# The feed-forward end of a decoder block: w_down blocks in the places of the last gate and up weights, sums on VectorE, stores on two queues

## What was changed

The places of w_down blocks 1 to 8 move from `yT` to the first half of `hT`, where the gate and up weights of pairs 18 and 19 were; their first loads wait for these pairs. The residual's quarters 0 and 1 take the second half of `hT` (after pairs 20 and 21), and quarters 2 and 3 go to `yT` (after the last up product). In each of the first three quarters, blocks 0 to 7 are done block by block and 8 to 10 tile by tile; in the last, 0 to 3 and 4 to 10. The add and the multiplication by `g_final` go from GpSimd to VectorE. Each tile's store is split: columns 0 to 1023 on SyncE's queue, 1024 to 2047 on GpSimd's. The first product of each bank waits for that bank alone, no longer for all of `actT`.

```diff
         def x2(dc):
-            return xflat[:, 4096 * dc:4096 * dc + 4096].rearrange("p (t c) -> p t c", c=512)
+            t = xflat[:, 4096 * (dc + 2):4096 * (dc + 3)] if dc < 2 else yf32[:, 4096 * (dc - 2):4096 * (dc - 1)]
+            return t.rearrange("p (t c) -> p t c", c=512)
 
         def wdslot(k):
             i = k % WD
-            t = spare[:, 1024:2048].bitcast(BF16) if i == 0 else yflat[:, (i - 1) * 2048:i * 2048]
+            t = spare[:, 1024:2048].bitcast(BF16) if i == 0 else hflat[:, (i - 1) * 2048:i * 2048]
...
         def f_sp(sp):
...
-                sp.wait_ge(f_up, 4 * (NPAIR - NSLOT + dc) + 4)
+                sp.wait_ge(f_up, 4 * (NPAIR - 2 + dc) + 4 if dc < 2 else 2 * NF)
                 sp.dma_start(out=x2(dc), in_=x1d[:, dc, :, :]).then_inc(f_x1[dc], 16)
...
             for tt in range(8):
-                sp.wait_ge(f_ot, tt + 1)
                 sp.wait_ge(f_oa, 2 * tt + 2)
-                for q in range(4):
-                    sp.dma_start(out=rows_of_tile(out, tt, q).rearrange("m (c d) -> m c d", d=512),
-                                 in_=xflat[32 * q:32 * q + 32, :].rearrange("p (c t d) -> p t c d", t=8, d=512)[:, tt]).then_inc(f_out, 16)
-            sp.wait_ge(f_out, 16 * 32)
+                store_half(sp, tt, 0, xflat[:, 8192:16384])
+            sp.wait_ge(f_outs[0], 16 * 32)
+            sp.wait_ge(f_outs[1], 16 * 32)
+
+        def store_half(eng, tt, half, t):
+            for q in range(4):
+                eng.dma_start(out=rows_of_tile(out, tt, q)[:, 1024 * half:1024 * half + 1024].rearrange("m (c d) -> m c d", d=512),
+                              in_=t[32 * q:32 * q + 32, :].rearrange("p (c t d) -> p t c d", t=8, d=512)[:, tt]).then_inc(f_outs[half], 16)
 
         def f_gps(pool):
...
             for k in range(44):
                 dc, fb = k // 11, k % 11
-                if k in (17, 28, 39):
-                    f_gps_sums(pool, dc - 1)
                 if k >= WD:
                     dcu, fbu = (k - WD) // 11, (k - WD) % 11
-                    if fbu == 10:
+                    if fbu >= 8:
                         pool.wait_ge(f_down, 8 * (dcu + 1))
                     else:
-                        pool.wait_ge(f_use, 10 * dcu + fbu + 1)
+                        pool.wait_ge(f_use, 8 * dcu + fbu + 1)
                 elif 0 < k:
-                    pool.wait_ge(f_up, 2 * NF)
+                    pool.wait_ge(f_up, 4 * (NPAIR - NSLOT + (k - 1) // 4) + 4)
                 pool.dma_start(out=wdslot(k), in_=wdv[:, fb * 4:(fb + 1) * 4, dc * 512:(dc + 1) * 512]).then_inc(late_w[k % WD], 16)
...
+            for tt in range(8):
+                pool.wait_ge(f_ot, tt + 1)
+                store_half(pool, tt, 1, yf32)
...
         def f_vec(dve):
...
+            def weigh(n):
+                dc, tt = n // 8, n % 8
+                x = x2(dc)[:, tt, :]
+                dve.wait_ge(f_gfin[dc % 2], 16 * (dc // 2 + 1))
+                dve.wait_ge(n_sq, n + 9)
+                dve.tensor_tensor(out=x, in0=x, in1=gfin[dc % 2], op=ALU.mult).then_inc(f_g, 1)
             for n in range(24):
                 dc, tt = n // 8, n % 8
+                x = x2(dc)[:, tt, :]
                 dve.wait_ge(f_down, n + 1)
                 if n >= 3:
                     dve.wait_ge(f_x2, n - 2)
                 dve.tensor_tensor(out=sg[n % 3][:], in0=ps[tt], in1=gt2[:, dc * 512:(dc + 1) * 512], op=ALU.mult).then_inc(f_tD, 1)
+                dve.wait_ge(f_x1[dc], 16)
+                dve.wait_ge(f_tD, n + 1)
+                dve.tensor_tensor(out=x, in0=x, in1=sg[n % 3][:], op=ALU.add).then_inc(f_x2, 1)
+                if n > 0:
+                    weigh(n - 1)
+            weigh(23)
...
             def bank_free(dc, tt):
-                if dc == 0:
-                    pe.wait_ge(f_act, 2 * NF)
+                if dc == 0 and tt < 4:
+                    pe.wait_ge(f_silu, 2 * NF - 3 + tt)
+                elif dc == 0:
+                    pe.wait_ge(f_act, 2 * NF - 7 + tt)
                 else:
                     pe.wait_ge(f_tD, 8 * (dc - 1) + tt + 1)
 
             for dc in range(4):
-                for fb in range(11 if dc < 3 else 2):
+                for fb in range(8 if dc < 3 else 4):
                     arrived_wd(11 * dc + fb)
-                    if fb in (0, 10):
+                    if fb == 0:
 
                         for tt in range(8):
-                            if fb == 0:
-                                bank_free(dc, tt)
+                            bank_free(dc, tt)
                             for fi in range(4):
                                 mm = down(dc, fb, fi, tt)
-                            if fb == 10:
-                                mm.then_inc(f_down, 1)
                     else:
                         for fi in range(4):
                             for tt in range(8):
                                 mm = down(dc, fb, fi, tt)
-                    if fb < 10:
-                        mm.then_inc(f_use, 1)
-
-            for tt in range(8):
-                for fb in range(2, 11):
-                    if tt == 0:
-                        arrived_wd(33 + fb)
-                    for fi in range(4):
-                        mm = down(3, fb, fi, tt)
-                mm.then_inc(f_down, 1)
+                    mm.then_inc(f_use, 1)
+
+                for tt in range(8):
+                    for fb in range(8 if dc < 3 else 4, 11):
+                        if tt == 0:
+                            arrived_wd(11 * dc + fb)
+                            if dc == 0 and fb == 10:
+                                pe.wait_ge(f_act, 2 * NF)
+                        for fi in range(4):
+                            mm = down(dc, fb, fi, tt)
+                    mm.then_inc(f_down, 1)
```

More of the change, by code:

```diff
@@ L1595, in build @@
         yflat = h2T[:].rearrange("p a b -> p (a b)")
+        yf32 = yflat.bitcast(F32)
         def x2(dc):
-            return xflat[:, 4096 * dc:4096 * dc + 4096].rearrange("p (t c) -> p t c", c=512)
+            t = xflat[:, 4096 * (dc + 2):4096 * (dc + 3)] if dc < 2 else yf32[:, 4096 * (dc - 2):4096 * (dc - 1)]
+            return t.rearrange("p (t c) -> p t c", c=512)
         def wdslot(k):
             i = k % WD
-            t = spare[:, 1024:2048].bitcast(BF16) if i == 0 else yflat[:, (i - 1) * 2048:i * 2048]
+            t = spare[:, 1024:2048].bitcast(BF16) if i == 0 else hflat[:, (i - 1) * 2048:i * 2048]
             return t.rearrange("p (f c) -> p f c", c=512)
@@ L1607, in build @@
         f_gfin = [sem("f_gfin%d" % i) for i in range(2)]
-        f_gate, f_up, f_silu, f_act, f_use, f_down, f_tD, f_x2, f_g, f_r, f_ot, f_oa, f_out = (
-            sem("f_" + n) for n in ("gate", "up", "silu", "act", "use", "down", "tD", "x2", "g", "r", "ot", "oa", "out"))
+        f_gate, f_up, f_silu, f_act, f_use, f_down, f_tD, f_x2, f_g, f_r, f_ot, f_oa = (
+            sem("f_" + n) for n in ("gate", "up", "silu", "act", "use", "down", "tD", "x2", "g", "r", "ot", "oa"))
+        f_outs = [sem("f_out%d" % i) for i in range(2)]
         def f_sp(sp):
@@ L1638, in f_gps @@
                 dc, fb = k // 11, k % 11
-                if k in (17, 28, 39):
-                    f_gps_sums(pool, dc - 1)
                 if k >= WD:
                     dcu, fbu = (k - WD) // 11, (k - WD) % 11
-                    if fbu == 10:
+                    if fbu >= 8:
                         pool.wait_ge(f_down, 8 * (dcu + 1))
                     else:
-                        pool.wait_ge(f_use, 10 * dcu + fbu + 1)
+                        pool.wait_ge(f_use, 8 * dcu + fbu + 1)
                 elif 0 < k:
-                    pool.wait_ge(f_up, 2 * NF)
+                    pool.wait_ge(f_up, 4 * (NPAIR - NSLOT + (k - 1) // 4) + 4)
                 pool.dma_start(out=wdslot(k), in_=wdv[:, fb * 4:(fb + 1) * 4, dc * 512:(dc + 1) * 512]).then_inc(late_w[k % WD], 16)
-        def f_gps_sums(pool, dc):
-            pool.wait_ge(f_x1[dc], 16)
             for tt in range(8):
[L1654 to L1657, removed]
-            for tt in range(8):
-                n = 8 * dc + tt
-                pool.wait_ge(n_sq, n + 9)
-                pool.tensor_tensor(out=x2(dc)[:, tt, :], in0=x2(dc)[:, tt, :], in1=gfin[dc % 2], op=ALU.mult).then_inc(f_g, 1)
+                pool.wait_ge(f_ot, tt + 1)
+                store_half(pool, tt, 1, yf32)
         def f_actv(act):
```

## What the kernel has to compute

```python
        x = x + gt1 * (y @ w_out[l])
        h = rmsnorm(x, g_ffn[l]) * (1.0 + sc2) + sh2
        f = (jax.nn.silu(h @ w_gate[l]) * (h @ w_up[l])) @ w_down[l]
        x = x + gt2 * f
    return rmsnorm(x, g_final)
```

## Where the time went without the edit

| | before |
|---|---|
| time, median of 3 runs | 2327.34 us |
| the profiled execution: its own time | 2318.45 us |
| its span, slowest core | 2316.9 us |
| spans of the 8 cores | 2294.8 to 2316.9 us |
| TensorE matmul busy | 1819.8 us, 79% |
| VectorE, ScalarE, GpSimd busy | 774.4, 616.7, 530.6 us |
| chain of waits, gate and up products (L1736) | 26% of the span |
| chain of waits, w_down products (L1740) | 12% |
| chain of waits, transfers of w_down into yT | 1% |
| one issue of a w_down block on GpSimd (L1649) | 0.74 to 0.81 us |

### Its profile

How to read it: one execution, slowest core, us unless ns; L and a number is a source line. 1 busy time by engine, 2 the same in 40 slices (tenths; PEclk the granted TensorE clock), 3 DMA queues, 4 the chain that set the end, 5 groups by cost and what they waited for, 6 DMA issues and landing times.

```text
span 2316.9 us, 28519 instructions; the slowest of 8 cores (2294.8 to 2316.9 us)
## 1 busy us (share of the span) xinstructions
PE 1819.8 (79%) x10320; PEld 870.8 (38%) x10320; DVE 774.4 (33%) x1195; ACT 616.7 (27%) x1083; POOL 530.6 (23%) x479
## 2 busy tenths in 40 slices
PE   1327979998994547565266879999999999899988
PEld 0114445543552223233133434444444444344433
DVE  7418544412452376757334640101101001000013
ACT  1006546633663224333142330000000000000012
POOL 1100133211331075554042320000100000141340
PEclk9667989998997768778588989999999999999989
DMA  9994335114956676754789448555566641836635
GB/s 160 154 166 174 84 50 65 20 26 65 129 88 83 84 112 100 113 96 89 137 177 190 127 97 113 73 73 73 73 81 82 82 91 73 146 44 97 101 56 140
DMA packets 291802, 230.72 MB, mean 100 GB/s; under 512 B 90544, under 2 KB 273328, under 8 KB 287184
## 3 DMA queue, kind: packets, MB, share of 16 engines
q0 software_dynamic: 227696, 149.96, 47.5%
q1 hardware_dynamic: 63968, 78.94, 12.7%
HBM read 345.61 MB, written 23.10 MB: 159 GB/s over the span
## 4 chain that ended last, share of the span: by engine, by line
PE 62%; DMA 12%; DVE 11%; issue 5%; ACT 4%; POOL 3%; SPq 2%; another core or an unknown queue 1%; DVEq 0%; POOLq 0%; ACTq 0%
PE ps L1736 26%; PE ps L1740 12%; PE ps L660 6%; DMA hT<-w_mod 5%; PE ps L650 4%; DMA wbig<-w_mod 3%; PE ps L1220 3%; PE ps L1578 2%; DMA wbig<-w_out 2%; PE ps L173 1%; SPq L848 1%; DVE GAb L1134 1%; DMA yT<-w_down 1%; PE ps L734 1%; PE ps L700 1%
## 5 line engine op out<-in xcount | busy, mean ns | idle before, releaser
L1736 PE MATMUL ps<-yT,hT 128*128 128x512 bf16 x2816 | 609.9, 380 | 1.5 <-ACTq L141 1.5
L1736 PEld LDWEIGHTS ps<-yT,hT 128*128 128x128 bf16 x2816 | 276.0, 98 | 335.2 <-issue 4.3
L1740 PE MATMUL ps<-yT,actT 128*128 128x512 bf16 x1248 | 279.8, 386 | 11.2 <-DMA yT<-w_down 11.2
L1689 DVE TENSOR_TENSOR actT<-ps,sg 128x512 bf16<-128x512 f32 x88 | 60.9, 692 | 553.5 <-PE ps L1736 553.5
L1220 PE MATMUL ps<-hT,wu 128*128 128x512 bf16 x512 | 132.1, 422 | 111.5 <-DVE mrow L181 72.0
L1668 ACT ACTIVATE sg<-ps 128x512 f32<-128x512 f32 x88 | 52.5, 597 | 547.7 <-PE ps L1736 547.7
L1740 PEld LDWEIGHTS ps<-yT,actT 128*128 128x128 bf16 x1248 | 123.1, 99 | 165.6 <-issue 23.0
L660 PE MATMUL ps<-hT,wkqs 128*128 128x512 bf16 x768 | 176.1, 383 | 0.0
L734 PE MATMUL ps<-hT 128*128 128x512 bf16 x128 | 46.5, 543 | 121.6 <-DMA hT<-w_mod 121.6
L363 POOL TENSOR_TENSOR spare<-spare,sinT 128x512 f32<-128x512 f32 x48 | 60.9, 1269 | 352.5 <-ACT spare L420 352.4
L1411 POOL DMA_DIRECT2D hT<-w_gate x22 | 25.3, 1149 | 468.0 <-PE ps L1736 456.2
(11 more groups left out here) (290 smaller groups left out, 2388.1 us busy)
## 6 DMA issues: line engine op xcount, KB each, us to landing
wbig<-w_mod POOLq DMA_DIRECT2D x16, 2048.0 KB, 16.7
hT<-w_gate POOLq DMA_DIRECT2D x22, 1024.0 KB, 9.5
hT<-w_up POOLq DMA_DIRECT2D x22, 1024.0 KB, 13.7
yT<-w_down POOLq DMA_DIRECT2D x39, 512.0 KB, 11.5
hT<-w_mod POOLq DMA_DIRECT2D x8, 2048.0 KB, 45.8
wkqs<-w_in POOLq DMA_DIRECT2D x16, 512.0 KB, 6.9
yT<-xb SPq DMA_DIRECT2D x8, 1024.0 KB, 5.7
hT<-xb SPq DMA_DIRECT2D x32, 256.0 KB, 5.7
```

The costliest lines, as they stand in the source:

```text
L1736: mm = pe.matmul(ps[bank], lhsT=wt[:, kt, f2 * 128:(f2 + 1) * 128], rhs=h2T[:, kt, tsl], start=(kt == 0), stop=(kt == KT - 1))
L1740: return pe.matmul(ps[tt], lhsT=actT[:, 4 * fb + fi, tt * 128:(tt + 1) * 128], rhs=wdslot(11 * dc + fb)[:, fi, :], start=(fb == 0 and fi = ...
```

## Forecast, written ahead of the run

TensorE was taken to bound the w_down stage, waiting only for w_down blocks. From 2327.3 us, 20.7 removed (start about 9.0, last quarter 11.7) and 2 given back by the stores make 2308.6; predicted 2308, between 2298 and 2318.

## Measured

Run time went down by 0.86%.

| | before | after |
|---|---|---|
| time, median | 2320.45 us (6 runs) | 2302.82 us (6 runs) |
| ratio after to before | | 0.9914, 95% interval 0.9893 to 0.9936 |
| profiled execution: its time, its span | 2318.45, 2316.9 us | 2299.96, 2298.4 us |
| spans of the 8 cores | 2294.8 to 2316.9 us | 2280.2 to 2298.4 us |
| w_down stage on TensorE, last up product to last matmul | 324.9 us | 304.05 us |

The kernel became 0.9% faster, clear of noise and inside 2%. Some runs of either kernel are some per cent longer, with a lower clock on the cores of one die; the medians count them and the ratio leaves them out, so it is the better measure, and by it 20 us are gained. The stage lengths are those of the slowest core; over the eight cores the stage took 318.5 to 324.9 us before and 304.05 or 304.06 after.

The account below looks back on a forecast made before the run.

Parts of the forecast that it names:

- The floor of the stage: w_down stage on TensorE: at the full clock 256 matmuls take 55.42 us, so its 1408 need 304, against 325.
- The end: After VectorE's last operation: half the store lands over GpSimd's queue, 5.3 us behind four issues of 0.75; 2 us given back.
- VectorE's load: VectorE in the w_down stage: three operations of 0.7 us a tile, 2.3 with waits, inside the 2.6 of 12 matmuls.
- The feared way to the other side: w_down stage: held blocks land as late as 30.7 us, TensorE waits four times some 5, store tail costs 5: 2332 us.
- The level: Time of the whole kernel: 2308 us, between 2298 and 2318; chance 0.96 of staying within 2%.
- The start wait: Start of the w_down stage: 1.0 us for the last product, 5.4 for late-asked blocks, 2.65 for slower matmuls; about 9.0 removed.
- The last quarter: End of the w_down stage: blocks asked for behind GpSimd's sums, 24 matmuls worth 5.2 us take 16.9; 11.7 us removed.

## Review

### Why the prediction was right, and where its reasons were not

The main cause: the w_down stage of TensorE, 1408 matmuls in a row, went from 324.9 to 304.05 us on the slowest core because the blocks of w_down now lie ready when they are needed. Of the 20.9 us, 9.0 were lost at the start of the stage and 11.8 in its last quarter, as idle time and as the low clock behind it. With the blocks 1 to 8 asked for late again and nothing else changed, the ratio went back to 0.9996; with the sums on GpSimd again and only two blocks done ahead of the last quarter's tiles, to 0.9974.

Point by point.

- The floor of the stage. Foretold from 55.42 us for 256 matmuls: 304 us. Measured: 304.05, with no wait. Right.
- The end. The prediction had 2 us given back by the half of the stores that goes over GpSimd's queue. The end came 8.2 us after VectorE's last operation, before 6.4: 1.8 us. With both halves on SyncE's queue it was 5.7. Right, in size and in cause, though two terms of the sum were off and cancelled: the four issues took 2.1 us where 3.0 were reckoned, but began only 0.6 us after VectorE's end.
- VectorE's load. Foretold: 2.3 us a tile in a period of 2.6. The trace has 2.1 us a tile: a period of 2.59 with 0.50 idle. With the sums moved back to GpSimd the kernel ran at 0.9916 of the time before, with them on VectorE at 0.9914: VectorE is not in the way.
- The feared way to the other side, that the blocks held to a quarter's end land late and TensorE waits four times: none was waited for in any quarter, on any core.
- The level. Foretold 2308 us, measured 2302.8, ratio 0.9914. The ratio applied to the 2327.3 us from which the prediction started gives 2307.3; the rest is that the kernel before came down to a median of 2320.45 with more runs, which has nothing to do with the change.

Two reasons were only partly right, although their sum was.

The start wait. The step said that TensorE waited "since blocks 1 to 8 are asked for only when the up weights are done". With these blocks asked for at that same late moment, but the residual's transfers held back for eight blocks, TensorE waited 0.6 us (0 to 1.9 on the eight cores) and the ratio was 0.9914, all of the gain. With the blocks late and three 2 MB transfers of the residual beside them it waited 19.3 us and the ratio was 0.9996, all of the gain lost. The missed link is that SyncE's residual transfer started in the same microsecond as block 1 and shared the DMA engines with it: on the slowest cores block 1 took 6.9 us without such a transfer, 12.6 beside one, as in the kernel before, and 25.6 beside three (5.5, 9.5 and 19.3 on the four cores that come to the stage earlier), where the work on the first block of w_down covers at most 6.9. Being late and being crowded each needed the other. The Trainium skill, in "DMA: Bandwidth & Descriptors", section "Issuing engines are not separate DMA queues", states that transfers issued by ScalarE, SyncE or GpSimd run on the same 16 DMA engines and interleave; the three landings agree. The prediction did name three transfers of the residual that share the queues, but only as a danger to the blocks held to a quarter's end. It did not put the one of the kernel before beside block 1, and so did not see that the change moves two more to that very moment, and that asking early is what makes this harmless.

The last quarter. The step said that the blocks are asked for behind GpSimd's sums, and named no other cause; that they are needed 29 us after the quarter's end in the new order stood there only as a margin. With the sums back on GpSimd alone: no wait, 0.9916. With only two blocks ahead of the tiles in place of four, sums on VectorE: no wait on four cores, the slowest among them, and 0.7 to 1.4 us on the others, 0.9922. With both: the five blocks are waited for again, 6.3 us idle, the stage 8.4 us longer, 0.9974. So a late request and an early need were required together, and either half of the change takes all or nearly all of this stall away by itself. The 3.4 us between 8.4 and the 11.8 lost before are, as far as the traces tell, those of a third part: with the last three blocks of each earlier quarter done tile by tile, GpSimd's sums end 2.6 us sooner after the quarter. No run undid that part. The prediction's sum took each gain once and so came out right. For the last quarter that was luck: had only one of the two halves been changed, the same sum would have been nearly right too, and for a wrong reason.

What stays open: the kernel before with nothing but its last residual transfer held back was not tried, nor were the waits bank by bank undone alone. By the landing times it should win most of the first 9 us, but 1.0 of them was the wait for the last product, which is removed by letting each bank's first product wait for that bank alone. The exact share of either in the gain is therefore argued, not shown. Why block 1 takes longer on the later core of each pair of neighbours is open too.

### What to carry to other kernels

When a transfer that the busiest engine waits for lands late, look at what every other queue asked for in the same microsecond, before moving its own request: delaying a transfer that is needed more than 100 us later, as the residual is here (asked for at 1980.9, first added at 2115.7 or later), can be worth as much as asking earlier. A stall has two ends, the moment of asking and the moment of need, and moving either by enough removes it (here to within 1.6 us), so that a change that moves both has paid twice for one gain. Put a kernel's last store on the queue that completes soonest, even if that queue must then issue all of it.

### What the runs showed of the hardware

- What idle time costs depends on when the clock falls. Before, TensorE was idle once for 3.18 us and four times for 0.7 in the last quarter; four matmuls then took 1.87 us and eight 3.57, 0.43 apart, and 11.8 us were lost for 5.9 of idle time. With the sums on GpSimd and only two blocks ahead of the last quarter's tiles, four gaps of 1.5 us left the groups of four at 1.02 us, and 8.4 us were lost for 6.3. The granted clock, in the windows of the two traces (the clock is the third number from the end). Before:

```profile
2236.00:2242.00 6.00, 3.17 (x8) 0.85 (x8) 0.00 (x0) 0.00 (x0) 0.00 (x0) 0.68 1.24 206
2242.00:2248.00 6.00, 4.26 (x10) 0.88 (x8) 0.00 (x0) 0.00 (x0) 0.00 (x0) 0.50 1.12 185
```

With the sums on GpSimd and two blocks ahead:

```profile
2234.00:2240.00 6.00, 2.72 (x12) 0.84 (x11) 0.00 (x0) 0.00 (x0) 0.00 (x0) 1.00 1.24 206
2240.00:2246.00 6.00, 2.98 (x11) 0.95 (x10) 0.00 (x0) 0.00 (x0) 0.00 (x0) 0.85 0.91 151
```

The first kept its full clock while it stood idle from 2234.9 to 2238.1 (granted clock 1.00) and fell to half, the lower of the clock's two levels (1.2 of 2.4 GHz), just as the matmuls came back, so that all of the five groups ran at the low level. The second kept its full clock until 2244, past four of its five waits. The length of the gaps alone does not decide this: in the same execution, core 5 fell to the low level in its second wait, 1.5 us long, and lost 7.3 us for 4.0 of idle time.

- With half of the last store on GpSimd's queue, the kernel ends well after its data has moved. In the kernel after nothing moves in the last 2.4 us (windows, last two numbers are the share of the DMA engines and GB/s). In the kernel before data moves until 0.4 to 0.9 us from the end, and with all stores on SyncE's queue until 0.4 to 0.8:

```profile
2294.00:2296.00 2.00, 0.00 (x0) 0.00 (x0) 0.00 (x0) 0.00 (x0) 0.00 (x0) 0.50 0.52 163
2296.00:2298.40 2.40, 0.00 (x0) 0.00 (x0) 0.00 (x0) 0.00 (x0) 0.00 (x0) 0.50 0.00 0
```

What fills these 2.4 us no run here tells.
